# Retention loop of a hybrid decoder layer: key transposes moved ahead of the value projection, into the output's PSUM bank

### Which function is being tuned?

```
def step(state, qkv):
    qc, kc, vc = qkv
    scores = jnp.einsum('bthd,bshd->bhts', qc, kc) * intra_decay[None]
    o = (jnp.einsum('bhts,bshv->bthv', scores, vc)
         + jnp.einsum('bthd,bhdv->bthv', qc, state) * q_decay)
    new_state = chunk_decay * state + jnp.einsum('bthd,bthv->bhdv', kc * k_decay, vc)
    return new_state, o
state, o = lax.scan(step, state0, (to_chunks(q), to_chunks(k), to_chunks(v)))
branch_ret = (jax.nn.silu(g) * head_rms(o)) @ w_ret_o
```

### Which lines change?

The two transposes of a chunk's keys go right behind the scores, ahead of the value projection, and write bank 6 (bfloat16 columns 0 to 255) in place of bank 7. With them goes the wait for `go_ok` (and, in the first turn, for `xt_ev`), since bank 6 is the output's. The wait for the masked scores stays where the output begins, and the wait for the key copy `kd_ok` moves there from the state addition, because the output's first matmul now overwrites what the copy reads. ScalarE's copy reads bank 6. Nothing is added or left out, and the other engines' orders stay.

```diff
-            kt = bfbank(7)[:, 512:768].rearrange("p (a b) -> p a b", b=128)
+            kt = bfbank(6)[:, 0:256].rearrange("p (a b) -> p a b", b=128)
...
             ins.then_inc(sc_full, 1)
+            if due(go_ok, n):
+                eng.wait_ge(go_ok, n)
+            if n == 0:
+                if due(xt_ev, 7):
+                    eng.wait_ge(xt_ev, 7)
+            for hf in range(2):
+                ins = eng.transpose(kt[:, hf, :], qk[:, 2 + hf, o0:o0 + 128], ident[:])
+            ins.then_inc(kt_full, 1)
             if n + 1 < N:
                 v_proj(n + 1)
             else:
                 a_unit(0, 0)
 
             if due(scm_ok, n + 1):
                 eng.wait_ge(scm_ok, n + 1)
-            for hf in range(2):
-                ins = eng.transpose(kt[:, hf, :], qk[:, 2 + hf, o0:o0 + 128], ident[:])
-            ins.then_inc(kt_full, 1)
-
+            if due(kd_ok, n + 1):
+                eng.wait_ge(kd_ok, n + 1)
             if due(v_ev, n + 1):
                 eng.wait_ge(v_ev, n + 1)
-            if due(go_ok, n):
-                eng.wait_ge(go_ok, n)
-            if n == 0:
-                if due(xt_ev, 7):
-                    eng.wait_ge(xt_ev, 7)
             ins = eng.matmul(PS[:, 6, :], scm[n % 2], vb[n % 3], start=True, stop=(c == 0))
...
             ins.then_inc(o_full, 1)
 
-            if due(kd_ok, n + 1):
-                eng.wait_ge(kd_ok, n + 1)
             if due(sst, n):
                 eng.wait_ge(sst, n)
...
-            eng.activation(out=kdt[n % 2], in_=bfbank(7)[:, 512:768], func=AF.Copy, scale=cst[:, 132 + h:133 + h]).then_inc(kd_ok, 1)
+            eng.activation(out=kdt[n % 2], in_=bfbank(6)[:, 0:256], func=AF.Copy, scale=cst[:, 132 + h:133 + h]).then_inc(kd_ok, 1)
```

### Where does the old version spend its time?

How to read it: one execution, slowest core, us unless ns; L and a number is a source line. 1 busy time by engine, 2 the same in 40 slices (tenths; PEclk the granted TensorE clock), 3 DMA queues, 4 the chain that set the end, 5 groups by cost and what they waited for, 6 DMA issues and landing times.

```text
span 1576.8 us, 23353 instructions; the slowest of 8 cores (1558.5 to 1576.8 us)
## 1 busy us (share of the span) xinstructions
PE 1480.5 (94%) x7960; PEld 729.9 (46%) x7960; DVE 706.1 (45%) x850; ACT 517.4 (33%) x913; POOL 240.5 (15%) x442
## 2 busy tenths in 40 slices
PE   2788999998999999999999979999999999999997
PEld 1333433433443334555545545545554555455543
DVE  1556666655666564111146664455224222322246
ACT  3356444454445445111144431135210111011122
POOL 2222222123122122000023320012000000000011
PEclk9899999999999999999999999999999999999999
DMA  9397579569756957422121063053233330330013
GB/s 184 113 201 232 138 167 239 152 181 159 216 153 165 233 156 194 84 47 34 20 37 28 1 120 57 13 121 95 53 54 54 54 54 3 52 54 1 1 57 160
DMA packets 136852, 163.05 MB, mean 103 GB/s; under 512 B 39264, under 2 KB 94944, under 8 KB 136736
## 3 DMA queue, kind: packets, MB, share of 16 engines
q1 hardware_dynamic: 84816, 114.71, 25.9%
q0 software_dynamic: 51488, 46.66, 20.1%
q10 hardware_dynamic: 432, 0.18, 0.1%
HBM read 155.63 MB, written 44.17 MB: 127 GB/s over the span
## 4 chain that ended last, share of the span: by engine, by line
PE 83%; DMA 8%; DVE 3%; issue 2%; ACT 2%; SPq 1%; POOL 1%; DVEq 0%; POOLq 0%; ACTq 0%
PE PS L316 11%; PE PS L700 10%; PE PS L685 10%; PE PS L689 10%; PE PS L377 7%; PE PS L309 6%; PE PS L641 4%; PE PS L365 4%; PE PS L604 3%; PE PS L545 3%; PE PS L598 3%; PE PS L559 3%; DMA MT<-st_in 3%; DMA rss<-MT 3%; DMA W<-w_in 2%
## 5 line engine op out<-in xcount | busy, mean ns | idle before, releaser
L316 PE MATMUL PS<-W,XT 128*128 128x512 bf16 (+1 forms) x1088 | 260.1, 383 | 0.8 <-ACT TM L742 0.7
L685 PE MATMUL PS<-XT,W 128*128 128x384 bf16 (+2 forms) x880 | 171.6, 338 | 0.3 <-ACT XT L936 0.3
L689 PE MATMUL PS<-XT,W 128*128 128x384 bf16 (+2 forms) x880 | 171.6, 338 | 0.0
L1244 DVE TENSOR_TENSOR MT<-PS,TM 128x384 bf16<-128x384 f32 (+2 forms) x110 | 64.7, 588 | 238.6 <-PE PS L689 235.1
L948 ACT ACTIVATE TM<-PS 128x384 f32<-128x384 f32 (+2 forms) x110 | 56.7, 515 | 346.2 <-PE PS L685 284.8
L700 PE MATMUL PS<-W,MT 128*128 128x512 bf16 (+1 forms) x748 | 162.3, 379 | 0.0
L316 PEld LDWEIGHTS PS<-W,XT 128*128 128x128 bf16 (+1 forms) x1088 | 102.2, 98 | 112.0 <-issue 10.6
L309 PE MATMUL PS<-XT,W 128*128 128x384 bf16 (+2 forms) x640 | 124.3, 350 | 4.9 <-DMA W<-w_in 4.9
L1314 POOL TENSOR_TENSOR stat<-stat,cstt 128x1 f32<-128x1 f32 (+1 forms) x119 | 25.9, 218 | 636.5 <-ACT TM L820 319.5
L377 PE MATMUL PS<-GT,W 128*128 128x384 bf16 (+2 forms) x640 | 118.2, 338 | 0.0
L689 PEld LDWEIGHTS PS<-XT,W 128*128 128x128 bf16 x880 | 86.1, 98 | 67.5
(11 more groups left out here) (117 smaller groups left out, 1869.4 us busy)
## 6 DMA issues: line engine op xcount, KB each, us to landing
MT<-st_in SPq DMA_DIRECT2D x64, 512.0 KB, 5.6
rss<-MT SPq DMA_DIRECT2D x64, 512.0 KB, 3.8
W<-w_in POOLq DMA_DIRECT2D x16, 1024.0 KB, 25.0
W<-w_ffn_in POOLq DMA_DIRECT2D x10, 1024.0 KB, 10.2
GT<-xp SPq DMA_DIRECT2D x16, 512.0 KB, 8.9
TM<-xp SPq DMA_DIRECT2D x16, 512.0 KB, 3.5
yp<-TM SPq DMA_DIRECT2D x16, 512.0 KB, 2.6
TM<-cs SPq DMA_DIRECT2D x12, 384.0 KB, 8.1
```

The source lines that it names most:

```text
L316: ins = eng.matmul(PS[0:e - a, bank, :], XT[:, kc, a:e], w[:, kc, :], start=(kc == 0), stop=(kc == 7))
L685: ins = eng.matmul(PS[:, pr[0], 0:e - a], w[:, kc, (fl % 4) * 128:(fl % 4 + 1) * 128], XT[:, kc, a:e], start=(kc == 0), stop=(kc == 7))
L689: ins = eng.matmul(PS[:, pr[1], 0:e - a], w[:, kc, (fl % 4) * 128:(fl % 4 + 1) * 128], XT[:, kc, a:e], start=(kc == 0), stop=(kc == 7))
L1244: TT(out=MT[:, un[2], a:e], in0=PS[:, pr[1], 0:e - a], in1=SL[gi % 3][:, 0:e - a], op=ALU.mult).then_inc(f_done, 1)
```

### What were the times without the change?

| | |
|---|---|
| Median of 3 runs | 1587.05 us (1584.46 to 1596.69) |
| The profiled execution | 1578.31 us, span of its slowest core (core 5) 1576.8 us |
| Spans of the 8 cores | 1558.5 to 1576.8 us; core 0 has 1560.0 us |
| Retention loop on core 5 (first L445 to last L507) | from 61.3 to 616.5 us |
| TensorE busy in the span | 94% (VectorE 45%, ScalarE 33%, GpSimd 15%) |
| TensorE's granted clock, mean of core 5 | 0.988 of full speed |

### What happened to the run time?

New time over old: 0.9885, so faster.

The changed kernel takes 1571.74 us (median of 5 runs) against 1587.05 us before; the ratio is 0.9885 with a 95% interval of 0.9857 to 0.9914. In a second measurement it is 1565.65 against 1585.9, ratio 0.9865 (0.9842 to 0.9888). The forecast was 1570.8 us, a ratio of 0.9897. Neither interval reaches 1, so the gain is real; it is about 1%, 0.9 to 1.6% by the two intervals, and the forecast 1.03% lies inside the first of them and just outside the second.

What follows compares the result with a forecast made beforehand. TensorE, 94% busy, was taken as the bound, with only its loop waits able to pay. Gains of 10.8, 1.5, 2.5 and 2.25 less 0.8 made 16.3 us, from 1587.05 to 1570.8 us; range 1563 to 1581.

Steps and rivals of the forecast that it cites:

- Part 1: Ordinary chunks: transposes behind the scores let the key copy finish before the output, gaining 0.40 us per chunk.
- Part 2: Next waits: sample state limits the gain behind a rotation to 0.25 us; gated output's read and sample's cast cost nothing.
- Part 3: First chunks of heads 1 to 3, where one matmul covers the copy: gain 0.83 us, three times.
- Sure terms: Gains in ordinary chunks, behind rotations and in first chunks, without head 0's early loss of 0.8 us: 17.05 us.
- Part 4: Head 0 up to chunk 9: the key copy queues behind an input tile and the output waits too; loss 0.8 us.
- Part 5: Chunks 2 to 5 of heads 1 to 3, under weight loads: gain swallowed, counted as nothing; full worth 4.8 us.
- third rival: Longer gaps halve TensorE's clock, at most nine falls of 1.7 us, up to 1589 us; chance 0.05 together with a late copy.

Runs made afterwards that it cites:

- wait-alone run: Kernel before, with only the key copy's wait moved ahead of the output and the transposes left late in their old bank: 1610.22 us, ratio 1.019.
- swapped run: Kernel before, with the state addition's two waits exchanged, sample state first and key copy last: 1578.61 us, ratio 0.9986.
- spread loads: Next weights loaded one matrix each in turns 1, 5 and 9, not all in turn 1: kernel before 1562.64 us, changed kernel 1540.76 us.
- Light loads: Both kernels, with weights of heads 2, 3 and the first output projection loaded only in their first 128 rows: 1571.34 us before, 1547.55 us changed.
- bank 7 run: Against the changed kernel: early transposes still write bank 7, and the key copy's wait stays at the state addition: 1565.47 us, ratio 0.9879 to before.

### Why was the prediction right, and where it was not?

- **Part 1, 0.40 us in an ordinary chunk: right.** The addition moved from 3.00 to 2.61 behind the scores; the 20 others gained 7.88 / 20 = 0.39 each. The wait-alone run shows the cover to be 0.64. A part of the 0.40 was not the transposes' position, though: 0.11 us of it is the order of two waits, which the swapped run gets without moving anything. The prediction took 0.26 us as the signal's price; it is 0.14 where the wait is the last. That slip did not touch the forecast of this part, since the copy is ready well before the output either way.
- **Part 2, what is late next: right.** 1.63 / 6 = 0.27 behind a rotation against 0.25; the waits for the gated output and for the cast at nothing in the chunks that it was about, as taken.
- **Part 3: right.** 2.46 / 3 = 0.82 against 0.83.
- **Sure terms together:** the groups of the table, the six chunks 1 and 6 (2.28) and 0.4 for chunk 63 make 16.9 us against 17.05 foretold (16.3 and the 0.8 of part 4).
- **Part 4, -0.8 in the first ten chunks: its mechanism seen, its size not confirmed.** The output does stand behind the late copy (10.3 us of waits in four chunks), and in bank 7 it does not. But the traces that say what chunks 0 to 9 take with late transposes have means of 98.2, 99.0, 100.3 and 99.3 us, those of the change 99.9, 98.1 and 98.8. A loss of 0.8 is not there to be seen; with spread loads the changed kernel is 1.3 lower. Some things were left out of the working: chunk 0 gains 0.77 (9.55 to 8.78) and chunk 2 0.16 (8.69 to 8.53), and chunks 6 and 7 gain 0.1 to 0.2 each where nil was taken, which fits the 0.12 us of shorter signal. Against them chunk 1 loses 0.18 (9.55 to 9.73).
- **Part 5, nothing gained under loads: right in its cause, its size open within some us.** Light loads give the 4.8 us back whole, and with 7.7 us more work the stretch is no longer. Two pairs of traces have 2.0 us lost on top of nothing gained, which is not clear of their scatter. One sentence of the part is too simple: that the stretch ends when its bytes have arrived. Single cores last 98 to 115 us with the same bytes, and spreading the same loads takes the waits away; what counts is how late each state load comes.
- **The third rival, the clock, came true in part.** Stretches at the lower clock in these 12 chunks rose from 0.7 to 1.4 per core, 1.2 to 2.6 us; a single fall mostly cost 1.6 to 1.7 us, the price that the prediction took. It expected two or three new falls and left them out of the sum. These 1.4 us could be what turns "nothing" into a loss, but that the loss is real is not shown. How long TensorE waited does not settle whether its clock falls: in the changed kernel a wait of 2.0 us (core 1, chunk 20) was followed by a mean of 0.66, one of 3.3 us (core 2, chunk 21, second trace) by full speed. Here are the two state additions in the timeline, each followed by the stretch behind it (columns as in the earlier trace rows):

```profile
245.18 0.59 PE L478 MATMUL PS<-TM 128*128 128x512 bf16 x2 [2.02 <-DVE MT L1022]
```
```profile
245.00:250.00 5.00, 4.82 (x19) 2.43 (x20) 2.01 (x3) 1.04 (x1) 0.95 (x2) 0.66 1.08 239
```
```profile
259.71 0.59 PE L478 MATMUL PS<-TM 128*128 128x512 bf16 x2 [3.27 <-DVE MT L1022]
```
```profile
260.00:265.00 5.00, 5.00 (x27) 1.94 (x26) 3.36 (x4) 2.66 (x4) 0.00 (x0) 1.00 1.08 376
```

The Trainium skill (TensorE: Matmul & The Clock Gate, HAM oscillation) says that a TensorE that waits for DMA between bursts comes back at half its clock. The rows agree for some of the waits and not for others, as these two show.

- **The Trainium skill's rule on rotating banks** (Perfetto Trace Analysis, Matmuls) was weighed against the change. The bank 7 run bears the prediction's reading out: the groups outside the first ten chunks are equal with and without the shared bank within 0.1 us, and in head 0 the shared bank costs 0.3 us in each of chunks 6 and 7, 0.2 in chunk 2 and 0.55 in chunk 1.

The sum of 16.3 us was made on the profiled executions. By them the loop of the mean core ends 9.5 us earlier in the first pair and 18.1 in the second (last scores at 600.75, 606.43 before, 591.29, 588.32 after), 13.8 on average; the measured ratios are 18 and 21 us. The forecast is 0.9 us from the median of 1571.74 and 3.8 from that of 1567.0. Its nearness is therefore in part luck: its sure terms are shown to some hundredths, and the two scattering groups move any one trace by more than what is left open.

### What carries over to other kernels?

When a wait's cover is too short, look at where the producer's input is issued before looking at the consumer: two short transposes moved ahead of eight long matmuls hide the whole copy. A gain per turn is only kept in turns that the engine bounds; where loads make a stretch late it is swallowed, and longer waits can cost the clock as well, so level the loads first (here that alone was worth about as much as the change, ratio 0.9862, and it made the change worth its full 22 us). Among several waits ahead of one instruction, put the one that ends last at the end.

### What did the runs show of the hardware that I had not expected?

- A wait that ends last but is followed by another one, already satisfied, costs TensorE 0.10 to 0.12 us more than as the last of them: 0.25 to 0.26 us from ScalarE's end to the matmul's start before, 0.14 when swapped; and 0.14 to 0.15 from VectorE's end before, 0.25 when swapped. The Trainium skill (Perfetto Trace Analysis, Identifying Dependency Chains) says that instructions waiting on several engines may have extra semaphore instructions ahead of them; the swapped run agrees with such an instruction being passed after the wait, which was not looked at by itself.
- The four groups of chunks that no load bounds, 24 to 173 us long, repeat within 0.1 us over eight cores in each trace, and over all traces in which their code is the same. That makes differences of 0.01 to 0.03 us per chunk readable in one trace, while the intervals of the ratios are 0.2 to 0.6% wide on either side of the whole time.
